# Expert rows gathered by rank for all head and token pairs, first eight ranks found alone

**Profiler page.** The page is one execution under the profiler, slowest core; times in us unless marked ns, Lnnn a source line. Parts: engine busy times, 40 slices in busy tenths (PEclk is TensorE's granted clock), DMA queues, the critical chain, the costliest instruction groups (busy, mean ns, idle before and its releaser), DMA issues.

```text
span 253.7 us, 4151 instructions; the slowest of 8 cores (245.5 to 253.7 us)
## 1 busy us (share of the span) xinstructions
PE 181.6 (72%) x1594; PEld 114.1 (45%) x1594; DVE 124.1 (49%) x379; ACT 54.0 (21%) x124; POOL 83.0 (33%) x105
## 2 busy tenths in 40 slices
PE   8899999999969999899771000172178748968565
PEld 8788989877636687765540000010011101245111
DVE  1421887979831485611096910151299759700000
ACT  3326252354324664620310000200000000000000
POOL 4000005380010001500024774677267637741000
PEclk9999999999988999869997555555555555579985
DMA  7999999999999999994001999999999999999830
GB/s 185 303 327 314 356 275 268 329 254 300 273 284 306 241 282 274 331 207 182 0 16 42 282 311 305 349 327 337 326 320 302 338 318 337 323 319 342 307 128 29
DMA packets 18739, 67.52 MB, mean 266 GB/s; under 512 B 2208, under 2 KB 3232, under 8 KB 18208
## 3 DMA queue, kind: packets, MB, share of 16 engines
q1 hardware_dynamic: 9504, 33.71, 44.8%
q0 software_dynamic: 9216, 33.56, 40.5%
HBM read 66.93 MB, written 0.13 MB: 264 GB/s over the span
## 4 chain that ended last, share of the span: by engine, by line
DMA 51%; issue 22%; POOL 9%; DVE 6%; PE 5%; SPq 3%; another core or an unknown queue 1%; POOLq 0%; ACT 0%; DVEq 0%
DMA W<-in_wq 12%; DMA W<-in_gk 10%; POOL W L604 9%; DMA W<-in_v,E 8%; DMA W<-in_wout 7%; DMA W<-in_own 6%; DMA W<-in_w 6%; DVE E L1587 3%; DMA W<-in_gq 3%; PE PS L974 1%; PE PS L934 1%; DVE E L1209 1%; PE PS L917 1%; SPq L442 1%
## 5 line engine op out<-in xcount | busy, mean ns | idle before, releaser
L974 PE MATMUL PS<-E 96*128 96x512 bf16 x64 | 32.7, 621 | 23.8 <-issue 21.6
L1587 DVE SCALAR_TENSOR_TENSOR E<-W,PS 128x1024 f32<-128x1024 f32 x32 | 37.5, 1218 | 17.3 <-issue 15.2
L604 POOL DMA_INDIRECT W<-in_v,E x32 | 30.0, 937 | 21.0 <-issue 16.9
L604 POOL DMA_INDIRECT W<-in_u,E x32 | 30.2, 944 | 19.7 <-issue 12.2
L983 PE MATMUL PS<-W,E 128*32 128x256 f32 x256 | 24.6, 480 | 8.9 <-DMA W<-in_v,E 5.7
L974 PEld LDWEIGHTS PS<-E 96*128 96x128 bf16 x64 | 4.5, 112 | 51.2 <-issue 44.9
L508 POOL TENSOR_TENSOR E<-E,MHALF 128x1 f32<-128x1 f32 (+4 forms) x8 | 6.6, 822 | 58.1 <-DVE E L1468 15.1
L983 PEld LDWEIGHTS PS<-W,E 128*32 128x32 f32 x256 | 10.8, 128 | 22.6 <-issue 21.1
L953 PE MATMUL PS<-C,E 128*32 128x16 f32 x64 | 1.6, 210 | 26.9 <-DVE E L1252 14.7
L697 PE MATMUL PS<-E,W 128*128 128x256 f32 x64 | 15.0, 386 | 0.5 <-ACT E L1100 0.5
L1593 DVE TENSOR_TENSOR E<-X,PS 128x256 f32<-128x256 f32 x1 | 0.4, 422 | 30.5 <-PE PS L983 30.5
(11 more groups left out here) (274 smaller groups left out, 288.6 us busy)
## 6 DMA issues: line engine op xcount, KB each, us to landing
W<-in_wq SPq DMA_DIRECT2D x16, 512.0 KB, 7.7
W<-in_own SPq DMA_DIRECT2D x8, 524.0 KB, 7.4
W<-in_w SPq DMA_DIRECT2D x8, 512.0 KB, 7.4
W<-in_wout SPq DMA_DIRECT2D x8, 512.0 KB, 8.0
W<-in_gk SPq DMA_DIRECT2D x3, 1024.0 KB, 16.9
W<-in_kv SPq DMA_DIRECT2D x1, 2048.0 KB, 22.5
W<-in_gq SPq DMA_DIRECT2D x4, 512.0 KB, 6.7
W<-in_xkv SPq DMA_DIRECT2D x3, 520.0 KB, 8.3
```

Of the source, the lines that this page charges most:

```text
L604: g.indirect_dma_start(ring(n), None, dram["u" if n < OWN else "v"], bass.IndirectOffsetOnAxis(EROW[:, t:t + 1], 0)).then_inc(row_in[n % R ...
L974: last = mm(PS[:, k + i, :], SELX[0:PARTS * OWN, n % PAIRS], HB[0:PARTS * OWN, i * 512:(i + 1) * 512], start=True, stop=True)
L1587: v.scalar_tensor_tensor(JUNK[t % 2], ring(t), 1.0, PS[:, k:k + 2, :].rearrange("p k n -> p (k n)"), ALU.mult, ALU.mult, accum_out=DOTS[:, ...
```

**Old kernel.**

- median of 3 runs: 254.8 us (253.22 to 255.13)
- profiled execution: its time, its span: 256.52 us, 253.7 us on core 1 (the cores: 245.5 to 253.7 us)
- busy: PE, DVE, ACT, POOL: 181.6, 124.1, 54.0, 83.0 us
- HBM read: 66.93 MB, of which the gathers 33.56 MB
- last weights landed; first gather issued: 117.05 us; 136.25 us
- largest of 128: MAX8; its positions: FIND_INDEX8: 0.28 us; 0.09 + 0.29 us
- x1 times norm weights (128x256) on DVE; copy of the transposes on ACT: 0.42 us; 0.38 us
- one dot of a u gather on DVE (128x1024): 1.22 us, 32 of them
- issue of a gather on POOL: 0.94 us, every 1.21 us
- last wait of the chain: 21.12 us for a v gather issued at 228.72 us

**Task.**

```python
x = x + jnp.concatenate([o_a, o_b], axis=-1) @ w_out[l]
x = x + _peer(_rmsnorm(x, ffn_norm[l]), peer_w_query[l], peer_subkeys[l], peer_u[l], peer_v[l])

def _peer(h, w_query, subkeys, u_tab, v_tab):      # 8 heads, 16 experts each, 16384 experts, rows of 1024 f32
    qry = (hf @ w_query).reshape(T, PEER_HEADS, 2, PEER_DKEY // 2)
    s1 = jnp.einsum('thd,nd->thn', qry[:, :, 0], subkeys[0])
    s2 = jnp.einsum('thd,nd->thn', qry[:, :, 1], subkeys[1])
    v1, i1 = lax.top_k(s1, 16)
    v2, i2 = lax.top_k(s2, 16)
    cand = v1[..., :, None] + v2[..., None, :]     # 16 x 16
    cidx = i1[..., :, None] * 128 + i2[..., None, :]
    top_s, top_pos = lax.top_k(cand, 16)
    eidx = jnp.take_along_axis(cidx, top_pos)
    gate = jax.nn.softmax(top_s)
    act = gelu(einsum('td,thkd->thk', hf, u_tab[eidx]))
    return einsum('thk,thkd->td', gate * act, v_tab[eidx])
```

**Patch.**

- Gathers by rank. Partition 32j + t keeps its own head and token through the retrieval. Gather n fetches for every partition the row of rank n % 16 of f = n // 16; still 32 gathers of u and 32 of v, of 128 rows each. The transposes of expert numbers and gates, the selection matrices, the split of h into three parts, its 12 DMAs and the 64 spreading products go; instead four products (rep) put h of every token on its four partitions in four PSUM banks, once. Each v product has a coefficient matrix with the token's column.
- First eight ranks alone. The best of all is known from the first of each list and is gathered first; the next seven come from the 8 x 8 sums of the first eight of each list; the other eight follow from the full 16 x 16. So the gathers are released in units of 1, 7 and 8 for f = 0, and 8 and 8 for f = 1.
- The ring begins with the slots that the output weights held; from the 17th gather it waits for q 1.
- The DeltaNet step r0 goes ahead of the transposes of the probabilities (pt), and ot ahead of y0, with no filling products in it.
- x1 is transposed without the norm's weights, which VectorE applies when it copies the transposes out of PSUM.

```diff
     routed = [("q", 0), ("ss",), ("qyt", 0), ("sk", 0), ("q", 1), ("qyt", 1), ("sk", 1)]
-    routed += [(j, f) for f in range(HH) for j in ("rows", "gates")]
+    routed += [*(("rep", j) for j in range(JJ)), ("vout",)]
...
-        ("r1",), ("kvv", 1), ("sc",), ("s", 2), ("s", 3), ("x",), ("vtok", 0), ("vtok", 1), ("pt", 0), ("pt", 1),
-        ("r0",), ("pct",), ("pt", 2), ("pt", 3), ("og",), ("o",), ("y", 0), ("ot",), ("y", 1), ("h2t",)] + routed
+        ("r1",), ("vtok", 0), ("kvv", 1), ("s", 2), ("s", 3), ("sc",), ("x",), ("vtok", 1), ("r0",), ("pt", 0), ("pt", 1), ("og",),
+        ("pct",), ("pt", 2), ("pt", 3), ("o",), ("ot",), ("y", 0), ("y", 1), ("h2t",)] + routed
...
+SLOTS = [*range(8, 16), *range(4), *range(16, 20), *range(4, 8), *range(20, RING)]
+UNITS_IN = {0: 1, 1: 2, FEW: 3, TOPK: 4, TOPK + FEW: 5}
...
-            sp.wait_ge(s["split_ready"], 1)
-            for c in range(PARTS):
-                for j in range(JJ):
-                    sp.dma_start(HB[c * OWN:(c + 1) * OWN, j * YW:(j + 1) * YW], SPLIT[j * OWN:(j + 1) * OWN, c])\
-                        .then_inc(s["hb_in"], 16)
...
-                    pool.wait_ge(s["h2_ready"], 1)
-                    pool.wait_ge(s["split_hi"], 1)
-                    g.tensor_tensor(REST[:, 0], H2, SPLIT[:, 0], ALU.subtract).then_inc(s["split_mid"], 1)
-                    pool.wait_ge(s["split_mid"], 1)
-                    pool.wait_ge(s["split_hi"], 2)
-                    g.tensor_tensor(SPLIT[:, 2], REST[:, 0], SPLIT[:, 1], ALU.subtract).then_inc(s["split_ready"], 1)
...
-            for n in range(2 * OWN):
-                t = n % OWN
-                if n % PAIRS == 0 and n < OWN:
-                    pool.wait_ge(s["rows_ready"], n // PAIRS + 1)
+            for n in range(2 * HH * TOPK):
+                t = n % (HH * TOPK)
+                if n in UNITS_IN:
+                    pool.wait_ge(s["rows_ready"], UNITS_IN[n])
+                if n == TOPK:
+                    full(pool, "q", 1)
                 if n >= RING:
                     m = n - RING
-                    if m < OWN:
+                    if m < HH * TOPK:
                         pool.wait_ge(s["dots_ready"], m + 1)
                     else:
-                        pool.wait_ge(s["vdone"], m - OWN + 1)
-                g.indirect_dma_start(ring(n), None, dram["u" if n < OWN else "v"],
+                        pool.wait_ge(s["vdone"], m - HH * TOPK + 1)
+                g.indirect_dma_start(ring(n), None, dram["u" if n < HH * TOPK else "v"],
                                      bass.IndirectOffsetOnAxis(EROW[:, t:t + 1], 0)).then_inc(row_in[n % RING], 16)
...
                 elif kind == "ot":
-                    fill(b)
-                    warm(b, 3)
                     pe.wait_ge(s["oc_gdn"], 1)
                     transposes(b, [OG])
...
-                    pe.wait_ge(s["xf_ready"], 1)
-                    transposes(b, [XF[:, f * P:(f + 1) * P] for f in range(2)])
+                    evacuated(pe, "y", 1)
+                    transposes(b, [X[:, f * P:(f + 1) * P] for f in range(2)])
...
-                elif kind in ("rows", "gates"):
-                    zpad = (ZE if kind == "rows" else ZG)[:, T]
-                    pe.wait_ge(s["z_zero"], 2)
-                    pe.wait_ge(s["idx_ready" if kind == "rows" else "gates_ready"], T + 1)
-                    for i in range(2):
+                elif kind == "rep":
+                    pe.wait_ge(s["h2_ready"], 1)
+                    end(mm(b[:, 0:YW], const("same")[rows(T)], H2[rows(T)], start=True, stop=True))
+                elif kind == "vout":
+                    for t in range(HH * TOPK):
+                        n = HH * TOPK + t
+                        pe.wait_ge(s["coef_ready"], t // CHUNK + 1)
+                        pe.wait_ge(row_in[n % RING], 16 * (n // RING + 1))
                         for j in range(JJ):
-                            last = mm(b[rows(j), 0:PAIRS], zpad[:, (1 - i) * TOPK:(1 - i) * TOPK + 2 * TOPK],
-                                      IDENT[:, j * OWN + i * PAIRS:j * OWN + (i + 1) * PAIRS], start=i == 0, stop=i == 1)
-                    end(last)
+                            last = mm(b[rows(j), 0:YW], COEFZ[:, t], ring(n)[:, j * YW:(j + 1) * YW],
+                                      start=t == 0, stop=t == HH * TOPK - 1)
+                        last.then_inc(s["vdone"], 1)
...
-            pe.wait_ge(s["selx_ready"], 1)
-            pe.wait_ge(s["hb_in"], 16 * PARTS * JJ)
-            for job in JOBS[-BANKS:]:
-                evacuated(pe, *job)
-            for n in range(OWN):
-                if n >= BSLOTS:
-                    pe.wait_ge(s["dots_ready"], n - BSLOTS + 1)
-                k = 2 * (n % BSLOTS)
-                for i in range(2):
-                    last = mm(PS[:, k + i, :], SELX[0:PARTS * OWN, n % PAIRS], HB[0:PARTS * OWN, i * 512:(i + 1) * 512],
-                              start=True, stop=True)
-                last.then_inc(s["bcast"], 1)
-            for t in range(OWN):
-                n = OWN + t
-                pe.wait_ge(s["coef_ready"], t // CHUNK + 1)
-                pe.wait_ge(row_in[n % RING], 16 * (n // RING + 1))
-                for j in range(JJ):
-                    last = mm(PS[rows(j), 2 * BSLOTS, 0:YW], COEFZ[:, t], ring(n)[:, j * YW:(j + 1) * YW],
-                              start=t == 0, stop=t == OWN - 1)
-                last.then_inc(s["vdone"], 1)
...
-                    if kind == "h2t":
-                        A(REST[:, 1], X, ACT.Square, accum_out=xss).then_inc(s["x1_sq"], 1)
+                elif kind == "h2t":
+                    evacuated(act, "y", 1)
+                    A(REST, X, ACT.Square, accum_out=xss).then_inc(s["x1_sq"], 1)
...
+            def first(f):
                 job = ("sk", f)
                 full(dve, *job)
-                dve.wait_ge(s["z_zero"], 2)
+                dve.wait_ge(s["z_zero"], 1)
                 carrier()
-                two, k = range(2 * f, 2 * f + 2), slice(f * TOPK, (f + 1) * TOPK)
-                best([KV[:, i] for i in two], [KI[:, i] for i in two], [bank(*job)[:, i * P:(i + 1) * P] for i in range(2)],
-                     [KS[:, i] for i in two], job)
+                two = range(2 * f, 2 * f + 2)
+                scores = [bank(*job)[:, i * P:(i + 1) * P] for i in range(2)]
+                k = slice(0, FEW)
+                for i, sc in zip(two, scores):
+                    ins = v.max(KV[:, i, k], sc)
+                hold(ins)
+                for i, sc in zip(two, scores):
+                    ins = v.max_index(KI[:, i, k], KV[:, i, k], sc)
+                hold(ins)
+                copied = v.tensor_copy(KIF[:, f, :, k], KI[:, 2 * f:2 * f + 2, k])
+                shape = [P, FEW, FEW]
+                if f == 0:
+                    link(copied)
+                    v.scalar_tensor_tensor(EROW[:, 0:1], KIF[:, 0, 0, 0:1], float(NKEYS), KIF[:, 0, 1, 0:1], ALU.mult, ALU.add)\
+                        .then_inc(s["rows_ready"], 1)
+                hold(v.tensor_tensor(FEWC, bc(KV[:, 2 * f, k], 2, shape), bc(KV[:, 2 * f + 1, k], 1, shape), ALU.add))
+                grid = FEWC.rearrange("p a b -> p (a b)")
+                hold(v.max(RES[:, f, k], grid))
+                hold(v.max_index(POS[:, f, k], RES[:, f, k], grid))
+                decode(f, 0, FEW, FEWEQ)
+            def second(f):
+                job = ("sk", f)
+                two = range(2 * f, 2 * f + 2)
+                k, low = slice(FEW, TOPK), slice(0, FEW)
+                for i, r in zip(two, range(2)):
+                    ins = v.match_replace(KS[:, i], KV[:, i, low], bank(*job)[:, r * P:(r + 1) * P], LOWEST)
+                release(ins, *job)
+                evacuated(dve, *job)
+                carrier()
+                for i in two:
+                    ins = v.max(KV[:, i, k], KS[:, i])
+                hold(ins)
+                for i in two:
+                    ins = v.max_index(KI[:, i, k], KV[:, i, k], KS[:, i])
+                hold(ins)
                 shape = [P, TOPK, TOPK]
                 v.tensor_tensor(CAND[:, f], bc(KV[:, 2 * f], 2, shape), bc(KV[:, 2 * f + 1], 1, shape), ALU.add)
-                hold(v.tensor_copy(KIF[:, f], KI[:, 2 * f:2 * f + 2]))
+                hold(v.tensor_copy(KIF[:, f, :, k], KI[:, 2 * f:2 * f + 2, k]))
                 grid = CAND[:, f].rearrange("p a b -> p (a b)")
-                best([RES[:, f]], [POS[:, f]], [grid], [grid])
-                v.tensor_scalar(POSU[:, 0, k], POS[:, f], 4, None, ALU.logical_shift_right)
-                link(v.tensor_scalar(POSU[:, 1, k], POS[:, f], TOPK - 1, None, ALU.bitwise_and))
-                both = [P, 2, TOPK, TOPK]
-                link(v.tensor_tensor(EQ[:, :, k], IOTA.unsqueeze(1).unsqueeze(2).to_broadcast(both), bc(POSU[:, :, k], 3, both),
+                hold(v.match_replace(grid, RES[:, f, low], grid, LOWEST))
+                hold(v.max(RES[:, f, k], grid))
```

(133 more changed lines are left out.)

25 lines of the change are left out of this document (2 added, 23 removed), and 2 rows, old and new, of the table vector.

**Estimate beforehand.** DMA was taken as the bound where the change acts. The gather stream starting 8.0 us ahead, plus one gather already done (1.6 us), gives 9.6 us: 254.8 - 9.6 = 245.2 us, range 241.0 to 250.0.

**After the run.** Change in run time: -2.8%.

The kernel after took 247.4 us (median of 10 runs, 245.11 to 258.08), beside 254.78 us for the kernel before, measured with it in 10 runs. The ratio is 0.972, with a 95% interval from 0.9665 to 0.9774: 2.8% faster, about 7.2 us (7.4 us between the two medians). The longest runs of either kernel (258.08 and 268.89 us) fell into a slower state of the chip, and the ratio leaves such runs out. The profiled execution took 246.97 us, with spans from 237.6 to 244.8 us.

A forecast was written before the change was run, and what follows sets the result against it.

The forecast's parts named there:

- the 9.6 us that it expected: Whole kernel: the gather stream runs 8.0 us ahead, with one gather already done (1.6 us), together 9.6 us.
- Its mechanism: Gather stream: DMA is full from the first gathers, so the end moves with their start, to 245.2 us.
- the shorter routing: First MAX8 to gathers: first issue after about 1.7 us, second 2.4 us later, at 128.2 instead of 137.68.
- the output products back to back: Before the routing: with ot ahead of both, y0 and y1 follow each other, which gives 2.3 us.
- the norm's weights off the way: At x1: the multiply by the weights (0.42 us) leaves the path, another replaces the copy, giving 0.4 us.
- the 105 that the prediction gives: Gather stream: one gather of 524 KB takes 1.6 us of DMA, and 64 take about 105 us.
- the 64 spreading products, the split of h and the transposes: Work removed beside the gathers: worth nothing by itself, since the bytes stay the same.
- The way to the other side: Routing of f = 1: three late restarts of 10 us empty the stream after 16 gathers, about 257 us; slower 0.02.

**Why the prediction was right, and where its terms were wrong.**

The prediction was 245.2 us, from 241.0 to 250.0, and 247.4 us were measured: inside the range, and about 7.2 us of the 9.6 us that it expected. Its mechanism held: the end moves with the start of the gathers. Of the three terms that were to bring the start forward one held, the shorter routing, and two hardly came, the output products back to back and the norm's weights off the way.

**The main cause is the earlier start of the gathers.** They start when the best rank is known and go on with the next seven, instead of waiting for all 16. With the first gather held back until all 16 ranks of the first half were known, and nothing else changed, the kernel took 253.53 us, 1.003 of the kernel before, where the whole change gives 0.972. That one wait holds the whole gain (three quarters of it, if only the three fastest of its ten runs are taken). The traces say it with less noise: from the end of the output products to the second gather it is 18.8 us in the kernel before and with the first gather held back, and 11.8 us in the kernel after, in the median core of each.

**DMA sets the end, and nearly keeps it.** The prediction said that DMA is full from the first gathers on and that the end moves with their start. It does: in the mean of the 8 cores the second gather is issued 7.3 us earlier than before (126.9 against 134.3) and the last packet of the gathers comes 7.0 us earlier (237.3 against 244.3). From that issue to the last packet it is 109.8 us in the median core before and 110.5 after. With the first gather held back, and with filling products on TensorE ahead of r0, the end moved with the start too: 4.6 us later for 5.9 us, and 4.3 us earlier for 4.0 us. One slip is not in the sum: 64 gathers of 1.6 us are 102 us and not the 105 that the prediction gives; the engines were busy with them for 102.5 us each before and 103.5 after, in the median core.

**TensorE's work there is worth nothing that could be measured.** The prediction gave no time for the 64 spreading products, the split of h and the transposes. With 24 products of no use put back in their place (21 us of TensorE, where the 64 took 32.7) the kernel took 246.1 us, 0.978 of the kernel before, and nothing waited for them; by the times alone up to 2 us are possible. With the early start and the new order both undone, so that of the change little more than the missing work is left, it took 254.2 beside 253.6 us.

**The routing was sized right.** It forecast 6.8 us less from the first MAX8 to the second gather (two searches and a cast for the first rank, some ten small operations for the next seven). In the median core it is 10.87 us before and 3.96 after: 6.9 us less.

**The 0.4 us at x1 did not come.** The prediction took 0.4 us off because VectorE applies the norm's weights while it copies the transposes. From the end of the output products to the first MAX8 it is 7.92 us before and 7.84 after, 0.1 us. The transposes of x1 are queued behind eight filling products on TensorE, and these end after x1 is complete, so TensorE's own queue takes the time that VectorE gives (core 3 of the kernel after; x1 is complete at 113.60 us, the transposes start at 113.98):

```profile
112.99 1.16 PE L613 MATMUL PS<-ONES 128*128 128x128 f32 x8
113.18 0.42 DVE L1502 TENSOR_TENSOR X<-X,PS 128x256 f32<-128x256 f32 x1 [1.36 <-PE PS L893]
...
113.98 0.38 PE L603 MATMUL PS<-C,X 128*128 128x128 f32 x2
```

That these products are what holds the transposes back is read from the order of the rows; no run left them out.

**The term that missed most is the 2.3 us for the output products back to back.** The prediction read y0 and y1 4.2 us apart, for products of 1.93 us, and took the difference as gained once ot stands ahead of both. They are back to back after, yet y1 ends only 0.3 us earlier in the median core (114.79 against 115.10), and with the old order put back the time did not change (0.9705 against 0.972). What the order gives, TensorE's clock takes: in the new order TensorE stands idle for 1.28 us ahead of r0, and between there and y0 the granted clock falls on all cores of four traces of that order (from 106 to 108 us it is 0.50 on 28 of 32 and below 1.00 on the others), against 6 of 24 cores at 0.50 with the old one. At 1.2 GHz r0 takes 1.89 us instead of 0.98 and o 2.03 instead of 1.14, and y0 starts 1.3 us later. Five filling products ahead of r0 kept the clock at 1.00 on every core there and made the kernel 4.0 us faster, 241.63 against 245.60 us on the same chip. So at one clock the term is there: from r1, the DeltaNet product ahead of the reordered part, to the end of y1 it is 18.2 us in the old order at the upper clock and 16.06 in the new one at the upper clock, 2.1 us less, but 19.6 to 20.3 in the kernel after, whose clock falls. The page "TensorE: Matmul & The Clock Gate" of the Trainium skill (Part 1, What's actually happening) says that the array's clock follows how busy TensorE has been of late, and that activity releases the throttle; the traces agree, with 0.50 after the idle stretch and 1.00 where it is filled.

**The core that the times were read from had lost the clock too.** The prediction took its times from core 1 of the kernel before, whose y0 began at 112.83 us, beside a median of 108.94. The busy table of that core shows the same loss of clock in the same place (the last three numbers are the clock, DMA share and GB/s):

```profile
104.00:106.00 2.00, 0.96 (x7) 0.79 (x6) 1.83 (x10) 2.00 (x10) 0.67 (x1) 0.84 0.96 303
106.00:108.00 2.00, 2.00 (x12) 2.00 (x12) 0.22 (x1) 0.93 (x5) 0.00 (x0) 0.50 1.00 274
```

Three of 8 cores lost it before. A sum of durations from such a core holds the loss in its starting point, and a reordering there changes how often it comes: that was a question the durations could not answer. So it is partly luck that the slowest core after has its second gather at 128.12 us, where 128.2 was forecast. Of the 9.6 us between the two slowest cores 6.8 are the routing and 0.1 is x1; 1.1 us came between r1 and the end of y1, where 2.3 were forecast, and 1.6 us because r1 itself began earlier on that core, which the change does not explain.

**The way to the other side came halfway.** The prediction feared that engines restart late once DMA is full, and that three such waits of 10 us in the routing of the second half would run the stream empty after 16 gathers. The row that it leaned on, 23.08 us of ScalarE, is not such a wait: ScalarE started 0.03 us after VectorE had made its input. The late one was VectorE, which stood idle for 11.99 us although the product that it reads was finished at 147.60 us (core 1 before):

```profile
147.19 0.41 PE L953 MATMUL PS<-C,E 128*32 128x16 f32 x16 [9.52 <-issue]
159.03 0.17 DVE L1545 CAST E<-PS 128x16 uint32<-128x16 f32 x1 [11.99 <-remote]
159.25 0.23 DVE L1248 TENSOR_SCALAR E<-E 128x16 f32<-128x16 f32 x1
```

After the change such waits are there, in smaller pieces, on cores 0 to 3 alone. On cores 4 to 7, with the slowest core 6 among them, VectorE has the second half's numbers ready without one, at 141 to 146 us (143.8 on core 6), and on core 6 GpSimd never pauses for more than 0.31 us after the second gather. On core 1 single waits of VectorE last up to 5.07 us, the numbers are ready at 163.6 us, and GpSimd pauses for 9.18 us ahead of the 25th gather:

```profile
158.16 0.42 DVE L1196 TENSOR_TENSOR E<-E 128x256 f32<-128x256 f32 x1 [4.50 <-issue]
...
163.81 0.93 POOL L582 DMA_INDIRECT W<-in_u,E  x1 [9.18 <-DVE E L1216]
```

DMA stayed nearly full all the same (0.99 of the time from 150 to 160 us, 0.91 from 164 to 168 us), since gathers had been issued ahead (busy table of core 1; VectorE is the third pair, the clock, DMA share and GB/s the last three numbers):

```profile
150.00:160.00 10.00, 0.00 (x0) 0.00 (x0) 1.12 (x8) 0.00 (x0) 3.74 (x4) 0.50 0.99 328
```

By the packets of the trace 21.6 of the 24 gathers before it had been moved when the 25th was issued: 2.4 gathers, or 3.8 us by an estimate of 1.6 us each, were left before the stream would have run empty. That the forecast was not missed to this side is a matter of this margin. Waits of over 1 us in this routing are on all of cores 0 to 3 in every trace with the early start (GpSimd pauses for up to 9.65 us, with the old order put back), and none is over 2 us where the first gather was held back. What makes VectorE wait, and on these four cores alone, stays open.

**What to carry to other kernels.**

Where the end is a DMA stream that is full from its first transfer, what there is to gain is an earlier first transfer: find the least that must be known to issue something (here the best rank, then eight of sixteen) and let the rest of the computation run beside the stream. Count how many transfers are issued ahead, on every core: engines that work beside the full stream can be late by 10 us and more. Work taken off TensorE in that stretch was worth nothing here. When instructions on TensorE are reordered, look at the granted clock of every core around each new idle stretch, and not at one core's durations: a gap of 1.3 us cost 4 us here, and filling it with products that compute nothing won them. And when an operation is taken off the way, look at what is queued behind it on the other engines: 0.4 us of VectorE gave 0.1 us.

**What was not expected of the hardware.**

- A gap of 1.28 us on TensorE ahead of r0 went with a clock of 0.50 for the following 8 us or so (on core 6 after it is 0.50 from 104 to 112 us); with the gap filled no core lost it. In the old order, with a gap of about 1.04 us a little later, 6 of 24 cores lost it. What decides between them on the same program was not tried.
- The last gathers land one by one at a fixed distance, while DMA as a whole is nearly idle. The timeline of TensorE on core 6 after, and the busy table of the same stretch:

```profile
234.62 1.08 PE L933 MATMUL PS<-W,E 128*32 128x256 f32 x8 [0.17 <-DMA W<-in_v,E]
235.86 1.08 PE L933 MATMUL PS<-W,E 128*32 128x256 f32 x8 [0.16 <-DMA W<-in_v,E]
237.13 1.08 PE L933 MATMUL PS<-W,E 128*32 128x256 f32 x8 [0.19 <-DMA W<-in_v,E]
```

```profile
230.00:235.00 5.00, 4.32 (x36) 0.92 (x32) 0.00 (x0) 0.00 (x0) 0.00 (x0) 0.50 0.39 159
235.00:238.00 3.00, 2.65 (x24) 0.46 (x16) 0.00 (x0) 0.00 (x0) 0.00 (x0) 0.50 0.09 36
```

A share of 0.09 is little more than one engine of 16, and 1.25 us is what eight rows of 4 KB take at the 159 ns that most row packets of this trace took. From the times of all packets, an engine is idle for 4.0 to 7.1 us of the last 25 us before the last packet in the mean of the 16 before the change, and for 3.5 to 8.7 us after it, by core. Whether it can be caught up was not tried.
